# A hybrid decoder block on eight cores: head pairs as 64-row products, and another order of loads and work in the opening

**Trace summary.** How to read it: one execution, slowest core, us unless ns; L and a number is a source line. 1 busy time by engine, 2 the same in 40 slices (tenths; PEclk the granted TensorE clock), 3 DMA queues, 4 the chain that set the end, 5 groups by cost and what they waited for, 6 DMA issues and landing times.

```text
span 368.4 us, 6307 instructions; the slowest of 8 cores (365.7 to 368.4 us)
## 1 busy us (share of the span) xinstructions
PE 355.0 (96%) x2507; PEld 327.9 (89%) x2507; DVE 282.6 (77%) x513; ACT 156.2 (42%) x240; POOL 111.1 (30%) x95
## 2 busy tenths in 40 slices
PE   8988999999999999999989999999999999999993
PEld 7866788788999999899979899999999999999882
DVE  1559879999999798699986795413867888886964
ACT  2356764623564416400286884034011112226932
POOL 1000222618999663670192000024001322220000
PEclk9999999999999999999999999999999999999998
DMA  7999923159699994133329522999999999758911
GB/s 189 326 331 319 328 81 116 29 142 280 154 308 323 305 336 155 57 116 114 116 66 308 198 78 96 286 304 306 322 300 334 333 329 332 245 175 282 325 77 58
DMA packets 23249, 81.75 MB, mean 222 GB/s; under 512 B 2738, under 2 KB 3506, under 8 KB 23092
## 3 DMA queue, kind: packets, MB, share of 16 engines
q1 hardware_dynamic: 21888, 77.93, 65.9%
q10 hardware_dynamic: 1332, 3.42, 3.9%
HBM read 78.44 MB, written 0.53 MB: 214 GB/s over the span
## 4 chain that ended last, share of the span: by engine, by line
PE 73%; DMA 8%; DVE 6%; POOL 5%; ACT 3%; issue 2%; SPq 1%; ACTq 0%; DVEq 0%; POOLq 0%
PE pair L519 42%; PE pair L509 8%; PE pair L511 8%; PE pair L510 8%; DMA x_in<-xT_dram 5%; DMA s_bc<-hs_dram 3%; PE pair L756 2%; POOL compared L1216 2%; POOL v_st L1280 2%; PE pair L598 1%; PE pair L705 1%; PE pair L600 1%; PE pair L743 1%; DVE xg L1354 1%; SPq L452 1%
## 5 line engine op out<-in xcount | busy, mean ns | idle before, releaser
L519 PE MATMUL pair<-hg,w_raw 128*128 128x130 f32 x704 | 79.1, 274 | 0.0
L519 PEld LDWEIGHTS pair<-hg,w_raw 128*128 128x128 f32 x704 | 78.9, 190 | 0.0
L519 PE MATMUL pair<-xo,w_raw 128*128 128x130 f32 (+1 forms) x512 | 59.0, 276 | 2.2 <-ACT v_st L1055 1.3
L519 PEld LDWEIGHTS pair<-xo,w_raw 128*128 128x128 f32 x512 | 58.1, 191 | 2.9 <-ACT v_st L1055 1.7
L423 POOL TENSOR_TENSOR w_lo<-w_raw,w_hi 128x1024 fp32r<-128x1024 f32 x13 | 31.3, 2413 | 80.9 <-ACT w_hi L870 80.9
L1429 DVE MAX8 top<-score 128x8 f32<-128x1024 f32 x32 | 39.2, 1226 | 1.0
L1430 DVE MATCH_REPLACE8 score<-top,score 128x1024 f32<-128x1024 f32 x32 | 38.7, 1209 | 0.0
L509 PE MATMUL pair<-xg,w_hi 128*128 128x512 f32 x80 | 32.2, 402 | 2.7 <-DVE xg L1354 2.6
L870 ACT CAST w_hi<-w_raw 128x1024 fp32r<-128x1024 f32 x31 | 31.5, 1048 | 3.9 <-DMA w_raw<-wts_dram 3.8
L510 PE MATMUL pair<-xg,w_hi 128*128 128x512 f32 x80 | 31.3, 391 | 0.0
L511 PE MATMUL pair<-xg,w_lo 128*128 128x512 f32 x80 | 31.2, 391 | 0.0
(11 more groups left out here) (257 smaller groups left out, 659.1 us busy)
## 6 DMA issues: line engine op xcount, KB each, us to landing
w_raw<-wts_dram SPq DMA_DIRECT2D x127, 512.0 KB, 7.8
x_in<-xT_dram SPq DMA_DIRECT2D x8, 512.0 KB, 18.1
x_tok<-xtok_dram SPq DMA_DIRECT2D x8, 512.0 KB, 10.0
k_st<-k_lo ACTq DMA_DIRECT2D x8, 256.0 KB, 9.6
s_bc<-hs_dram ACTq DMA_DIRECT2D x1, 1024.0 KB, 9.3
xo<-xo_dram SPq DMA_DIRECT2D x1, 528.0 KB, 4.1
x_res<-xo_dram SPq DMA_DIRECT2D x1, 528.0 KB, 5.2
cbias<-cbias_dram SPq DMA_DIRECT2D x1, 512.0 KB, 9.8
```

The costliest lines, as they stand in the source:

```text
L519: last = T.matmul(out, w_raw[s][:, first_block + k], x[:, k, cols], start=k == 0, stop=k == blocks - 1)
```

**Old kernel.**

| what | value |
|---|---|
| median of 3 runs | 369.08 us (367.89 to 369.15) |
| the profiled execution | 370.23 us, its span on the slowest core 368.4 us |
| spans of the eight cores | 365.7 to 368.4 us |
| TensorE matmul busy | 355.0 us (96%) |
| VectorE busy | 282.6 us (77%) |
| ScalarE busy | 156.2 us (42%) |
| GpSimd busy | 111.1 us (30%) |
| DMA | 81.75 MB, mean 222 GB/s |
| chain that ended last | PE 73%, DMA 8%, DVE 6%, POOL 5% |

**Task.**

```python
xn   = rms_norm(h, norm_mix_g)
proj = xn @ w_in                       # q | k | v | iq | ik | iw | conv h, B, C | gates
dots  = einsum('bqhd,bsd->bqhs', iq, ik)            # 8 index heads x 64, one shared index key
score = einsum('bqhs,bqh->bqs', relu(dots), iw)
score = where(causal, score, -inf)
top_val, top_idx = top_k(score, 256)
logits = einsum('bqhd,bqkhd->bqhk', q, k[top_idx]) * HEAD_DIM ** -0.5
attn   = softmax(logits) @ v[top_idx]
conv   = cb * causal_dwconv(cc * ch, conv_w)
h = h + (g_a * (attn @ w_attn_out) + g_c * (conv @ w_conv_out)) @ w_o
up = causal_dwconv(rms_norm(h, norm_ffn_g) @ w_up, ffn_conv_w)
h = h + (silu(gate) * val) @ w_down
return rms_norm(h, norm_final_g)
```

**Patch.** Two heads of a pair are multiplied together: three products of 64 rows each per head and half of the keys, alternating between rows 0 to 63 (even head) and 64 to 127 (odd head), in place of two products of 128 rows. The keys are kept as high and low part by pair (`kk`), without a move. The queue loads the index-key chunk and x first and the index-query chunks behind them; TensorE makes the index keys first, then two query chunks, and the first dots between the others. Token squares, own-token norm, warm-up, the gates' places and PSUM places are moved. The halo logits have the same number of products, with 64 weight columns in place of 128.

```diff
 def schedule():
-    o = ["osq"] + [("w", C_IQ + p) for p in range(HT - 1)] + ["iq", "ik", "iw", "iwt"]
-    o += [("dots", h) for h in range(NH - 1)] + [("k", 0), ("dots", NH - 1), "n0_bc", "hdots", "v7", ("k", 1)]
+    o = ["osq", "ik", ("w", C_IQ), ("w", C_IQ + 1), "iw", ("dots", 0), ("dots", 1), "iwt", ("w", C_IQ + 2)]
+    o += [("dots", 2), ("dots", 3), "iq"] + [("dots", h) for h in range(4, NH)] + [("k", 0), "n0_bc", "hdots", "v7", ("k", 1)]
...
-    after = {1: [("ga", 2)], 2: [("ga", 3)], 3: [("o", 0)], 4: [("ga", 4)], 5: [("o", 1), ("ga", 5)],
-             7: [("o", 2), ("ga", 6), ("o", 3), ("ga", 7)]}
+    after = {1: [("ga", 3)], 3: [("o", 0)], 5: [("o", 1)], 7: [("ga", 5), ("o", 2), ("ga", 6), ("o", 3), ("ga", 7)]}
     for hh in range(NH):
-        o += ([("s", hh + 2)] if hh + 2 < NH else []) + [("pt", hh)] + after.get(hh, [])
+        o += [("pt", hh)] + after.get(hh, [])
+        if hh % 2 == 0 and hh + 2 < NH:
+            o += [("s", hh + 2), ("s", hh + 3)] + ([("ga", 2 + hh)] if hh < 4 else [])
...
-        WARM_UP = 10
+        WARM_UP = 26
...
-            sp.dma_start(xo[:], xo_dram).then_inc(xo_in, 16)
             sp.dma_start(gain[:], gain_dram).then_inc(gain_in, 16)
-            for c in (C_IQ, C_IK, C_IQ + 1, C_KEY[0], C_IQ + 2):
-                load_chunk(c)
+            load_chunk(C_IK)
             for d in range(DT):
                 sp.dma_start(x_in[:, d], xT[d]).then_inc(x_loaded[d], 16)
-                if d == 0:
-                    load_chunk(C_IQ + 3)
+                if d == 1:
+                    sp.dma_start(xo[:], xo_dram).then_inc(xo_in, 16)
             sp.dma_start(iww[:], iww_dram).then_inc(iww_in, 16)
+            load_chunk(C_IQ)
+            load_chunk(C_IQ + 1)
             sp.dma_start(const[:], consts).then_inc(const_in, 16)
+            load_chunk(C_IQ + 2)
+            load_chunk(C_KEY[0])
+            load_chunk(C_IQ + 3)
...
+            def head_pair(names, r, hi, lo, keys_hi, keys_lo):
+                for name in names:
+                    take(name)
+                for cols in HALVES:
+                    for n, (x, keys) in enumerate(((hi, keys_hi), (hi, keys_lo), (lo, keys_hi))):
+                        for name, rows in zip(names, ROW_HALVES):
+                            last = T.matmul(psum(name)[:, cols], x[rows, r, 2:NQ], keys[rows, cols], start=n == 0,
+                                            stop=n == 2)
+                            if cols is HALVES[1] and n == 2:
+                                ends(last, name)
...
-            def index_dots(hh):
-                name, p, a = ("dots", hh), hh // 2, hh % 2
-                take(name)
-                for cols in HALVES:
-
-                    T.matmul(psum(name)[:, cols], iq_st[:, p, a, 2:NQ], ik_hi[:, cols], start=True, stop=False)
-                for cols in HALVES:
-                    last = T.matmul(psum(name)[:, cols], iq_st[:, p, a, 2:NQ], ik_lo[:, cols], start=False, stop=True)
-                ends(last, name)
...
+            index_queries(0)
+            index_queries(1)
...
+            index_dots(0)
...
+            index_queries(2)
+            index_dots(1)
+            index_queries(3)
...
+            first_products(("k", 0), C_KEY[0], 0)
+            first_products(("k", 0), C_KEY[0], 1)
+            pe.wait_ge(iq_lo_done, 2)
+            index_dots(2)
...
-            def logits(hh):
-                name, p, a = ("s", hh), hh // 2, hh % 2
-                take(name)
-                for cols in HALVES:
-
-                    T.matmul(psum(name)[:, cols], q_st[:, p, a, 2:NQ], k_st[:, hh, cols], start=True, stop=False)
-                for cols in HALVES:
-                    last = T.matmul(psum(name)[:, cols], q_pad[:, p, a, 2:NQ], k_st[:, hh, cols], start=False, stop=True)
-                ends(last, name)
...
-                if name[0] == "s":
-                    logits(name[1])
+                if name[0] == "s" and name[1] % 2 == 0:
+                    r = name[1] // 2
+                    head_pair([("s", 2 * r), ("s", 2 * r + 1)], r, q_hi, q_lo, kk[:, r, 0], kk[:, r, 1])
...
-                A.copy(k_hi[:], kf[:, p % 2])
-                A.copy(k_st[0:HD, 2 * p], kf[0:HD, p % 2])
-                A.copy(k_st[HD:P, 2 * p + 1], kf[HD:P, p % 2]).then_inc(k_st_done, 1)
-
-            def move_keys_lo(p):
-
-                act.wait_ge(k_lo_done, p + 1)
-                act.dma_start(k_st[HD:P, 2 * p].bitcast(f32), k_lo[0:HD, p % 2].bitcast(f32)).then_inc(k_moved[p], 16)
...
+                A.copy(kk[:, p, 0], kf[:, p % 2]).then_inc(k_hi_done, 1)
...
-            G.memset(q_pad[:].bitcast(f32), 0.0).then_inc(q_padded, 1)
-            pool.wait_ge(q_padded, 1)
```

More of the change, by code:

```diff
@@ L271, in build @@
     rank_out = [at("rank_out0", [S], bf16, CV + 5 * KB), at("rank_out1", [S], bf16, z[0])]
-    qb = at("qb", [NH * (P + 1)], f32r, z[0])
+    qb = at("qb", [HT * (HD + 2)], f32r, z[0])
     ga, gc = own("ga", [DT, NQ]), own("gc", [DT, NQ])
     iq_at = z[0]
-    iq_st = own("iq_st", [HT, 2, NQ], f32r)
-    q_st = own("q_st", [HT, 2, NQ], f32r, iq_at)
+    iq_hi, iq_lo = own("iq_hi", [HT, NQ], f32r), own("iq_lo", [HT, NQ], f32r)
+    q_hi = own("q_hi", [HT, NQ], f32r, iq_at)
     q_lo = own("q_lo", [HT, NQ], f32r)
@@ L350, in build @@
         keys_scaled = sem("keys_scaled")
-        k_st_done, k_lo_done, k_moved = sem("k_st_done"), sem("k_lo_done"), [sem(f"k_moved{p}") for p in range(HT)]
+        k_hi_done, k_lo_done, iqh_done = sem("k_hi_done"), sem("k_lo_done"), sem("iqh_done")
         iq_hi_done, iq_lo_done, iq_blocks_done = sem("iq_hi_done"), sem("iq_lo_done"), sem("iq_blocks_done")
-        q_padded = sem("q_padded")
-        q_f_done, q_lo_done, q_moved = sem("q_f_done"), sem("q_lo_done"), sem("q_moved")
+        iq_f_done = sem("iq_f_done")
+        q_f_done, q_lo_done = sem("q_f_done"), sem("q_lo_done")
         q_blocks_done = sem("q_blocks_done")
@@ L424, in low_part, with values_lo @@
                               ALU.subtract).then_inc(w_lo_done[lo_engine(c)], 1)
+        def values_lo(eng, who, t):
+            eng.wait_ge(v_f_done, t + 1)
+            if t % 2:
+                wait_evacuated(eng, ("v", t // 2))
+            else:
+                eng.wait_ge(v_hi_done, t // 2 + 1)
+            who.tensor_tensor(v_st[:, t, 0:VH, 1], by_head(v_f[t % 2][:]), v_st[:, t, 0:VH, 0].bitcast(f32),
+                              ALU.subtract).then_inc(v_lo_done, 1)
         def input_steps(d):
-            return HALVES if d < 2 else [slice(0, S)]
-        WARM_UP = 10
+            return HALVES if d in (0, 1, DT - 1) else [slice(0, S)]
+        WARM_UP = 26
         EARLY_GATES = 5
@@ L545, in first_products, with square_sums @@
                     ends(last, name)
-            pe.wait_ge(ones_set, 2)
+            pe.wait_ge(ones_set, 1)
             for n in range(WARM_UP):
                 T.matmul(psum("osq")[:, 0:P], ones[:], ones[:], start=True, stop=True)
[L551 to L563, removed]
+            def square_sums():
+                pe.wait_ge(own_squared, 1)
+                for d in range(DT):
+                    last = T.matmul(psum("osq")[:, 0:NT], ones[:], sq_own[:, d], start=d == 0, stop=d == DT - 1)
+                ends(last, "osq")
+            wait_low(pe, C_IK)
+            for k in range(DT):
+                first_products("ik", C_IK, k, sum(len(input_steps(d)) for d in range(k)) + 1)
+                if k == 1:
+                    square_sums()
             def four_pairs(name, first_chunk, x):
@@ L571, in four_pairs, with index_queries, index_dots @@
                     ends(last, name if p == HT - 1 else ("w", c))
+            def index_queries(p):
+                c = C_IQ + p
+                wait_loaded(pe, c)
+                ends(chunk_product(by_pair("iq")[:, p], c, 0, DT, xg_own, OWN2), "iq" if p == HT - 1 else ("w", c))
+            def head_pair(names, r, hi, lo, keys_hi, keys_lo):
[8 more added lines that the diff above has]
+                                ends(last, name)
+            def index_dots(r):
+                head_pair([("dots", 2 * r), ("dots", 2 * r + 1)], r, iq_hi, iq_lo, ik_hi, ik_lo)
+            take("iq")
             pe.wait_ge(own_gained, 1)
[L574 to L579, removed]
+            index_queries(0)
+            index_queries(1)
             take("iw")
@@ L584, in _ @@
             ends(last, "iw")
-            wait_low(pe, C_KEY[0])
-            first_products(("k", 0), C_KEY[0], 0)
+            pe.wait_ge(ik_hi_done, 2)
+            wait_evacuated(pe, "ik")
+            pe.wait_ge(v7_T_done, 1)
+            pe.wait_ge(iq_lo_done, 1)
+            index_dots(0)
             take("iwt")
@@ L591, in _ @@
             ends(T.transpose(psum("iwt")[:, 0:NH], iw_T[0:NH, 2:NQ], ident[0:NH, 0:NH]), "iwt")
-            def index_dots(hh):
-                name, p, a = ("dots", hh), hh // 2, hh % 2
-                take(name)
-                for cols in HALVES:
```

(169 more changed lines are left out.)

137 lines of the change are left out of this document (33 added, 104 removed).

**After the run.** Run time went up by 2.7%.

The changed kernel takes 378.99 us (median of 4, 377.35 to 379.81) against 368.81 us: a ratio of 1.027 (95% interval 1.025 to 1.030). The profiled execution took 379.46 us, its spans are 371.7 to 377.6 us by core. The forecast was 372 us, with a range of 361 to 377. Executions in the chip's slower state, in which the cores of a die show a lower clock and take some per cent longer, are left out of all medians.

What follows compares the result with a forecast made beforehand. The prediction took TensorE, 96% busy, to bound the kernel: 369.1 us, less 2.5 for the opening, plus 7 for the 64-row products, less 1 for fewer stalls, gives 372.6. It forecast 372 us, 361 to 377.

Steps and rivals of the forecast that it cites:

- the same sum: Whole kernel: 369.1 - 2.5 (opening) + 7 (products) - 1 (fewer stalls) = 372.6 us.
- TensorE bounds the kernel, almost without gaps, so the sum can be made of its work alone: Whole kernel: TensorE is 96% busy and almost gapless from 32 us on, its only long gaps in the opening.
- The pairs of 64-row products cost 0.43 to 0.51 us, so eight blocks add 6 to 9 us: Four dots and four logits blocks: six pairs take 2.6 to 3.1 us against 1.85 before, all on TensorE's path.
- the other side's mechanism: Dots and logits: both row halves stream at once, a pair costs 0.23 us, eight blocks save 3.7 us; faster 0.28.
- If the row halves stream at once, the kernel ends near 362: Dots and logits: a pair would cost 0.23 us and the eight blocks save 3.7 us; chance of faster 0.28.
- The opening gives back 2.5 us: Opening: x complete near 20 us, index-key products near 23.5 instead of 36.5, index queries (7.4 us) after; gain about 2.5 us.
- Fewer stalls near q and v give 1 us: Near q and v: fewer stalls may give 1 us; saved moves, key copies and padding lie off TensorE's path.
- The wrong price (+7 us): Dots and logits: the sum's term for 64-row pairs at 0.43 to 0.51 us each, from a range of 6 to 9.

**Why the prediction was wrong.**

The forecast was slower, 372 us (361 to 377), and it was slower: 379 us. The direction was right and most of the reason was not. That was luck: with the true price of the 64-row pairs, which saves 3.7 us instead of adding 7, the same sum gives 362 us, faster than the kernel before.

**The main cause.** The change lost its time in two orders of work, not in its products. First: it moved ScalarE's split of the second key chunk's weights from behind the fourth of the eight heads' dots to behind the last, so that TensorE stood 3.0 us on every core for their low part, and on six of eight cores ran at half clock for a time behind it (0.50 in 60 to 66 us on the slowest). With only that split put earlier the kernel took 373.7 us instead of 379.0: 5.3 us of the 10.2. Second: in the attention stage it puts two heads' logits together behind the transposes of the even head, and moves the gates that used to fill gaps. VectorE then waits 6.8 us for logits (3.7 us at the most before), ScalarE for VectorE, and TensorE for both, and the stage grew from 40.2 to 44.6 us on all cores, though TensorE was busy in it for 38.0 us against 38.3. The same order put into the old kernel, with its old products, made its stage 43.3 us and its time 0.9% longer (0.5 to 1.3%). So the order alone is 3.1 of the 4.4 us. The last 1.3 us come from the products, though these are cheaper: the even head's logits, for which VectorE waits, need six products of 0.23 us instead of four, and VectorE begins on them 0.47 us later at each of two pairs of heads. That is 0.95 us; the rest is a start of each of these blocks 0.17 to 0.18 us later. Both are read from the traces and not tested by a run of their own.

**"TensorE bounds the kernel, almost without gaps, so the sum can be made of its work alone."** True of the old kernel, and the step that left out most. In the old attention stage (40.2 us) TensorE was busy for 38.3 us, VectorE for 29.3 and ScalarE for 29.7, and in 214 to 222 us for 7.9, 6.4 and 6.9 of 8 us: there an order decides, and the prediction took the new order as mere movement. Nor did it ask when TensorE would arrive for the second key chunk, whose split had moved. Neither wait had a term; they cost 4.4 us and, with the low clock behind it, about 5.

**"The pairs of 64-row products cost 0.43 to 0.51 us, so eight blocks add 6 to 9 us."** This step failed outright. A pair starts together and costs 0.23 us; a block of twelve takes 1.59 us against 1.85 us for the eight products before. It was priced from six warm-up products on the slowest core, by the granted clock of 1.00 that the profile shows beside them. But that core has no clock entry before 14.33 us, and a stretch without one is shown as 1.00; the warm-up ran at half speed there. Two checks in the old trace would have told. The sixteen 132-column products right before the warm-up pairs started every 0.22 us, and the 130-column ones right behind them every 0.11 us. And on each of the seven other cores the last two warm-up pairs start 0.23 to 0.24 us apart, against 0.43 us on the slowest. "TensorE: Matmul & The Clock Gate" of the Trainium skill (Part 1, Seeing it yourself) cautions that the clock's trace events have been seen to be unreliable. In this case the trace does not bear that out: on all eight cores the spacing of products halves at the first recorded entry, and only the time before it has to be read without a clock. The page also states the overlap of row groups (Part 3), which the prediction had as the other side's mechanism, with a chance of 0.28 on faster; as a mechanism it was the true one.

**"If the row halves stream at once, the kernel ends near 362."** Only its first half came true. The cheaper logits lie in a stage where TensorE waits for others; with the two row halves issued one after the other instead of in alternation, each block took 2.2 us and the stage stayed at 44.6 us. Less work on an engine that waits gives nothing.

**"The opening gives back 2.5 us."** The index keys were through sooner than the old kernel's 35 to 37 us, but at 27 to 30 us and not at 23.5: VectorE had the own-token norm to make between its pieces of x (20.5 to 22.8 us on the slowest core), and the slowest core, alone of the eight, fell to 0.60 and 0.68 of the clock behind waits for x. Such stretches differ from trace to trace: in the trace of the kernel before five cores had one between 19 and 27 us, in that of the run with the earlier split six cores between 11 and 28 us. With the key-chunk wait removed, the halo scores start 0.4 us before those of the old kernel, in the mean of the cores. The cheaper dots, by some 0.3 us a block (1.59 us against 1.85) and so about 1 us in four blocks, are already in that, so by this estimate loading x first gained nothing. No run separated the two.

**"Fewer stalls near q and v give 1 us."** From the halo scores to the values took 77.9 us instead of 78.1, in the mean of the cores: 0.2 us.

The wrong price (+7 us) and the missing waits (about 5 and 4 us) had the same sign, so the sum came within 7 us of the measured time for reasons that had little to do with each other.

**What to carry to other kernels.**

When a diff moves work between engines, ask for each moved producer when its reader will arrive; a wait of 3 us can cost more than 3 us on TensorE through the clock. In a stage where one engine is nearly always busy and two others three quarters of the time, the order in which the first issues can be worth more than the cost of its products: here the order cost 3.1 us, and cheaper products did not help. Count when the first result that a consumer waits for is ready, not when the whole block is: here the block got shorter and its first result later. Before pricing by a stretch, check its speed by a product of known shape in it, start to start, and look at the same stretch on another core; a granted clock of 1.00 early in a profile can mean that none was recorded yet.

**What the runs showed of the hardware.**

- Products of 64 rows on opposite row halves start together, and each such pair takes 0.23 us for 512 columns, the price of one of 128 rows.
- They do so without alternation in the program as well: with six products of the even half and then six of the odd one, the odd half's first three overlapped with the even half's last three, and the block took 2.20 us instead of 1.59.
- The first products of an execution run at half speed, and how long differs by core: in the profiled execution of the old kernel until 14.3 us on core 2 and until 4.8 to 7.3 us on the seven others (the same products start every 0.22 us on core 2 and every 0.11 us on the others). The profile shows 1.00 for that time, as the clock record begins only at its end. Why core 2 was later is not known.
- The same 3.0 us wait of TensorE in the changed kernel was followed by stretches of half clock on six cores (0.50 to 0.89 in the mean of 60 to 66 us) and by full clock on the other two. Why is not known from these runs.
- The values' stage, of products of 448 columns, took 0.75 us more on all cores of the changed kernel (39.76 us) than on seven of the eight before (39.01; the eighth had 39.76); why is not known from these runs.
